# The fourth unit of a layer's first weight blocks, joined to the loop that normalizes the layer's input

**Profile.** The page is one execution under the profiler, slowest core; times in us unless marked ns, Lnnn a source line. Parts: engine busy times, 40 slices in busy tenths (PEclk is TensorE's granted clock), DMA queues, the critical chain, the costliest instruction groups (busy, mean ns, idle before and its releaser), DMA issues.

```text
span 2317.3 us, 39481 instructions
## 1 busy us (share of the span) xinstructions
PE 2249.8 (97%) x14069; PEld 1913.2 (83%) x14069; DVE 1460.8 (63%) x2101; ACT 1016.1 (44%) x1479; POOL 33.5 (1%) x35
## 2 busy tenths in 40 slices
PE   7999999999999999999999999999899999999998
PEld 5888888787777888888788888788789989889997
DVE  4874577776767872777532234776764577857765
ACT  5322234544556332225432234644554456455554
POOL 0000000000000000000000000000000000000000
PEclk9999999999999999999999999999999999999999
DMA  9664555312133653655333425442255644215321
GB/s 338 190 189 122 159 172 173 122 61 73 38 91 109 200 176 107 185 162 150 91 86 92 113 84 153 119 117 76 84 170 166 185 138 146 86 37 165 101 74 55
DMA packets 399399, 298.66 MB, mean 129 GB/s; under 512 B 13343, under 2 KB 361253, under 8 KB 399141
## 3 DMA queue, kind: packets, MB, share of 16 engines
q1 hardware_dynamic: 365322, 231.58, 34.3%
q10 hardware_dynamic: 33946, 65.35, 8.6%
HBM read 295.84 MB, written 1.06 MB: 128 GB/s over the span
## 4 chain that ended last, share of the span: by engine, by line
PE 83%; DVE 9%; ACT 3%; issue 3%; DMA 1%; POOL 0%; DVEq 0%; ACTq 0%; SPq 0%; POOLq 0%
PE banks L1091 24%; PE banks L1092 23%; PE banks L1093 23%; PE banks L1357 2%; ACT wh L1856 1%; DVE wl L2527 1%; DVE uR L2473 1%; DVE yT L2646 1%; PE banks L1191 1%; DVE hT L2651 1%; PE banks L1222 1%; PE banks L1308 1%; PE banks L955 1%; PE banks L1300 1%; PE banks L1039 1%
## 5 line engine op out<-in xcount | busy, mean ns | idle before, releaser
L1091 PE MATMUL banks<-uR,wh 128*128 128x512 f32 (+1 forms) x2368 | 828.2, 350 | 20.4 <-DVE uR L2473 15.6
L1092 PE MATMUL banks<-uR,wh 128*128 128x512 f32 (+1 forms) x2368 | 811.7, 343 | 0.0
L1093 PE MATMUL banks<-uR,wl 128*128 128x512 f32 (+1 forms) x2368 | 811.2, 343 | 0.0
L2527 DVE TENSOR_TENSOR wl<-wraw,wh 128x2048 fp32r<-128x2048 f32 (+2 forms) x202 | 423.8, 2098 | 323.1 <-ACTq L1784 311.8
L1856 ACT ACTIVATE wh<-wraw 128x2048 fp32r<-128x2048 f32 (+4 forms) x208 | 367.0, 1765 | 425.4 <-PE banks L1093 369.8
L1091 PEld LDWEIGHTS banks<-uR,wh 128*128 128x128 f32 x2368 | 449.4, 190 | 95.5 <-issue 21.1
L1093 PEld LDWEIGHTS banks<-uR,wl 128*128 128x128 f32 x2368 | 449.1, 190 | 52.7
L1092 PEld LDWEIGHTS banks<-uR,wh 128*128 128x128 f32 x2368 | 449.7, 190 | 49.2 <-issue 0.5
L1091 PE MATMUL banks<-gR,wh 128*128 128x512 f32 (+1 forms) x704 | 256.8, 365 | 1.5 <-DVEq L2378 1.3
L1092 PE MATMUL banks<-gR,wh 128*128 128x512 f32 (+1 forms) x704 | 255.3, 363 | 0.0
L1093 PE MATMUL banks<-gR,wl 128*128 128x512 f32 (+1 forms) x704 | 255.2, 363 | 0.0
(11 more groups left out here) (345 smaller groups left out, 2390.8 us busy)
## 6 DMA issues: line engine op xcount, KB each, us to landing
wraw<-in_ffn_w_in SPq DMA_DIRECT2D x176, 512.0 KB, 5.2
ada_buf<-in_ada_w ACTq DMA_DIRECT2D x24, 1280.0 KB, 6.0
wraw<-in_w_in SPq DMA_DIRECT2D x56, 512.0 KB, 4.7
wraw<-in_ffn_w_out SPq DMA_DIRECT2D x64, 384.0 KB, 4.2
wraw<-in_ffn_w_out SPq DMA_DIRECT2D x64, 320.0 KB, 4.5
ada_buf<-in_ada_w ACTq DMA_DIRECT2D x24, 768.0 KB, 4.5
wraw<-in_da_w_in SPq DMA_DIRECT2D x24, 512.0 KB, 4.6
wraw<-in_na_w_in SPq DMA_DIRECT2D x24, 512.0 KB, 4.5
```

The source lines that it names most:

```text
L1091: mm(o, a[0], b[0], start=first, stop=False)
L1092: mm(o, a[0], b[1], start=False, stop=False)
L1093: return mm(o, a[1], b[0], start=False, stop=last)
L2527: do(V.tensor_tensor(wl[:, s, 0:n], wraw[:, s, 0:n], wh[:, s, 0:n].bitcast(F32), ALU.subtract), w_lo)
```

**Old kernel.**

| | us |
|---|---|
| runs, median of 3 | 2321.78 (2321.51 to 2324.17) |
| profiled execution, its own time | 2319.09 |
| profiled execution, span | 2317.3 |
| TensorE busy | 2249.8 (97%) |
| VectorE busy | 1460.8 (63%) |
| ScalarE busy | 1016.1 (44%) |

**Computes.**

```
u = _modulate(_rmsnorm(h, g_pre), shift, scale)
a, b = jnp.split(u @ w_in, 2, axis=-1)
y = (jax.nn.silu(a) * b) @ w_out
return h + MACARON_W * gate * _rmsnorm(y, g_post)
```

**Change tried.** In three entries (da, ffn01, ffn10) the second half of block 1's low part moves from behind VectorE's loop into its third round, between low(1) and add(3), and TensorE multiplies chunk 0 of the fourth unit behind chunk 2 of the three others, and chunk 1 behind chunk 3. The other six chunks of the fourth unit follow the loop. In all five entries `together` now makes the fourth unit as well (in na and ffn11 all eight chunks of it behind the loop), so what stood between third and fourth unit, the adaLN turn of ffn10 and ffn11 and two waits for adaLN rows in da and na, comes behind the fourth. The fourth unit of da and na takes bank 7 in place of 5, and the first weighted sum waits for its copy.

```diff
@@ -589,6 +589,7 @@
+        JOINS, JOINED = 2, {"da": 2, "ffn01": 2, "ffn10": 2}
@@ -628,12 +629,12 @@
-            for n in range(-8, -5):
-                take(("unit", n), 6 if n == -6 else n + 10)
+            for n in range(-8, -4):
+                take(("unit", n), n + 12 if n >= -6 else n + 10)
...
-                if i is not None and n >= -5:
-                    take(("unit", n), n + 10 if n < -4 else None)
+                if i is not None and n >= -4:
+                    take(("unit", n))
@@ -656,7 +657,7 @@
-                bank = 6 if m == -6 else m + 10 if m < -4 else turn % 2
+                bank = m + 10 if m < -6 else m + 12 if m < -4 else turn % 2
@@ -1092,12 +1093,22 @@
-            def together(os, ws, rhs, waits, rhs2=None):
+            def together(os, ws, rhs, waits, rhs2=None, joined=0):
+
+                def unit(k, j):
+                    return product_step(os[j], both(ws[j // 2], k, slice(j % 2 * P, j % 2 * P + P)),
+                                        (rhs2 if j >= 2 and rhs2 else rhs)(k), k == 0, k == DC - 1)
 
                 for k in range(DC):
                     pe.wait_ge(u_ready, waits[k])
-                    ins = [product_step(o, both(ws[j // 2], k, slice(j % 2 * P, j % 2 * P + P)), (rhs2 if j == 2 and rhs2 else rhs)(k),
-                                        k == 0, k == DC - 1) for j, o in enumerate(os)]
+                    ins = [unit(k, j) for j in range(3)]
+                    if joined and k == JOINS or not joined and k == DC - 1:
+                        pe.wait_ge(w_lo, tl["w"].up())
+                    if JOINS <= k < JOINS + joined:
+                        unit(k - JOINS, 3)
+                for e in range(joined, DC):
+                    last_ = unit(e, 3)
+                ins.append(last_)
                 return ins
@@ -1157,23 +1168,22 @@
                 ws = first_weights()
-                os = [ga("unit", n) for n in range(-8, -5)]
-                for ins in together(os, ws, lambda k: both(u2, k), [u0 + 2 * (k + 1) for k in range(DC)]):
+                os = [ga("unit", n) for n in range(-8, -4)]
+                for ins in together(os, ws, lambda k: both(u2, k), [u0 + 2 * (k + 1) for k in range(DC)], joined=JOINED["da"]):
                     ins.then_inc(ga_full, 1)
-                w = weights(1, DC, 256)
                 pe.wait_ge(ada_rows, tl["ada"].n)
                 pe.wait_ge(ada_added, tl["ada"].n - 1)
...
-                        if n >= -5 and i in (0, 2, 4):
+                        if n >= -4 and i in (0, 2, 4):
@@ -1216,6 +1226,8 @@
                             if opsum.n:
                                 pe.wait_ge(o_taken, opsum.n)
+                            else:
+                                pe.wait_ge(ga_free[7], GA["unit", -5][1] + 1)
@@ -1257,11 +1269,10 @@
-                os = [unit_bank(m) for m in (-8, -7, -6)]
-                for ins in together([*os[0:2], os[2][:, 0:SEQ]], ws, lambda k: both(u2, k),
+                os = [unit_bank(m) for m in (-8, -7, -6, -5)]
+                for ins in together([*os[0:2], os[2][:, 0:SEQ], os[3][:, 0:SEQ]], ws, lambda k: both(u2, k),
                                     [u0 + 2 * (k + 1) for k in range(DC)], lambda k: both(u2, k, slice(CTX, T))):
                     ins.then_inc(ga_full, 1)
-                w = weights(1, DC, 256)
...
@@ -1291,6 +1302,8 @@
+                        if n == 1:
+                            pe.wait_ge(ga_free[7], NG["unit", -5][1] + 1)
@@ -1690,14 +1703,17 @@
                             if s and first and st != run[0] and not carries:
                                 ada_turn()
                             if first and s == 0:
-                                os = [gbank()[:, 0:T - c0] for a in range(3)]
+                                os = [gbank()[:, 0:T - c0] for a in range(3 if st == run[0] else 4)]
                                 if st == run[0]:
                                     made = head_together(os, u0)
                                 else:
                                     made = together(os, first_weights(), lambda k: both(u2, k, slice(c0, T)),
-                                                    [u0 + len(streams) * (k + 1) for k in range(DC)])
+                                                    [u0 + len(streams) * (k + 1) for k in range(DC)],
+                                                    joined=JOINED.get(st, 0))
                                 for ins in made:
                                     ins.then_inc(gemm_full, 1)
+                                continue
+                            if first and st != run[0]:
                                 continue
@@ -2665,6 +2681,9 @@
                     norm(to, c0, streams, k, rs)
                     if k:
                         low(to, streams, k - 1)
+                    if k == JOINS and to in JOINED:
+                        dve.wait_ge(w_hi, tl["split"].up())
+                        rest_columns(b, 1, w_lo)
                     if k + 1 < DC:
                         add(k + 1)
@@ -2674,8 +2693,9 @@
                 if FILLS.get(st) == 2:
                     ada_add(psum[1] if to in ("da", "na") else psum[7])
-                dve.wait_ge(w_hi, tl["split"].up())
-                rest_columns(b, 1, w_lo)
+                if to not in JOINED:
+                    dve.wait_ge(w_hi, tl["split"].up())
+                    rest_columns(b, 1, w_lo)
```

More of the change, by code:

```diff
@@ L1169, in da_heads @@
                     if i is not None:
-                        if n >= -5 and i in (0, 2, 4):
+                        if n >= -4 and i in (0, 2, 4):
                             w = weights((3 * g + i // 2) % 2, DC, 256)
-                        if n >= -5:
+                        if n >= -4:
                             o = ga("unit", n)
@@ L1274, in na_heads @@
                         ada_turn(psum[slot])
-                    if i is not None and m >= -5:
+                    if i is not None and m >= -4:
                         if m == -4:
```

**After the run.** Change in run time: +0.38%.

The changed kernel takes 2330.66 us (median of 7 runs, 2329.40 to 2331.72), the kernel before 2321.78 beside it (7 runs): a ratio of 1.0038, 95% interval [1.0028, 1.0048], 8.9 us slower. The profiled execution took 2329.40 us, its span is 2327.6. That is 10.3 us over the span of before; the profiled execution of before stood 2.7 us under its median, this one 1.3 under, and 10.3 - 2.7 + 1.3 = 8.9.

The account below looks back on a forecast made before the run. TensorE was taken to bound the kernel (83% of the chain). Terms 0.0 (da) + 1.3 (ffn01) + 4.4 (ffn10) + 2.8 (ffn11) = +8.5 us on the median 2321.78 gave 2330.3 us, range 2325.5 to 2334.0.

Parts of the forecast that it names:

- The insertion: In VectorE's loop, the low part ahead of add(3) makes everything from low(2) on 1.36 us late, bounds 1.22 and 1.5.
- The joined chunks, a draw: In three entries' loops, 1.37 us of TensorE idle time filled against 1.36 us delay: 0.0 us, bounds -0.15 and +0.15.
- What the draw hides, ffn01 +1.3: At ffn01's next weight block, later first units delay its chain, with less cover: +1.3 us, bounds +1.0 and +1.5.
- da 0.0: In da, a stall of about 1 us is absorbed by TensorE's later 1.62 us wait: 0.0 us, bounds 0 and +1.0.
- The turn in ffn10, +4.4: In ffn10, the adaLN turn behind the fourth unit delays VectorE's next low part: +4.4 us, bounds 4.0 and 4.5.
- the clock's fall, a rival at 0.30: In ffn10's new pause TensorE's clock falls, costing 1.3 us more, 2331.6 us in all; chance 0.30.
- The turn in ffn11, +2.8: In ffn11, the turn behind the fourth unit delays low part and a later load: +2.8 us, bounds +1.5 and +2.9.
- a load asked for 2.9 us later lands that much later: In ffn11, the sync queue requests the load after next 2.9 us late, and it lands 2.9 us late.
- The sum: Over da, ffn01, ffn10 and ffn11: 0.0 + 1.3 + 4.4 + 2.8 = +8.5 us, giving 2330.3 us; chance 0.50.
- ScalarE doesn't set the loop's end: Rival: ScalarE sets the end of VectorE's loop, taking up the insertion; +4.5 us, 2326.3 us, chance 0.10.
- nothing was given back behind ffn10: Rival: a later wait takes up the losses of ffn10 and ffn11; sum 0.0, 2321.8 us, chance 0.08.
- the chunks do run in the loop: Rival: the low part comes too late, so TensorE waits in the third chunk; it was given nothing.

Follow-up runs that it names:

- e3: Changed kernel with the adaLN turns of ffn10 and ffn11 put back and no chunks joined, low part still in VectorE's loop: 2325.16 us, ratio 1.0013.
- e1: Changed kernel with the adaLN turns of ffn10 and ffn11 put back ahead of the rest of the fourth unit, chunks still joined: 2321.33 us, ratio 1.0000.
- e4: Changed kernel with the adaLN turns put back, low part moved and two chunks joined in ffn01 only: 2322.25 us, ratio 1.0005.
- e8: Changed kernel with the adaLN turns put back, chunks still joined, and silu's table loaded ahead of ffn01's first unit: 2322.74 us, ratio 1.0003.
- e5: Changed kernel with unread spare matmuls behind the moved turn, 16 in ffn10 and 9 in ffn11: 2329.88 us, ratio 1.0040.
- e10: Repeat of the changed kernel with spare matmuls in the pauses of ffn10 and ffn11, beside the changed kernel itself: 2328.60 us against 2331.39.
- e6: Changed kernel with turns put back and no low part in the loop; seven high-part matmuls fill da's, ffn01's and ffn10's loops: 2319.95 us, ratio 0.9993.
- e2: Changed kernel with nothing joined and the low part behind the loop again, only the turns of ffn10 and ffn11 moved: 2330.05 us, ratio 1.0035.

**Why the prediction was right, point by point.**

- **The insertion**, 1.36 us: measured 1.36, and 1.36 to 1.42 at the entries' ends where nothing pays for it (e3).
- **The joined chunks, a draw**: in ffn01 the fourth unit ends 738.44 + 0.23 = 738.67, 23.95 us behind the first chunk; the prediction had 739.4 - 715.47 = 23.9. Shown from both sides, by e3 and by the change.
- **What the draw hides, ffn01 +1.3**: measured +1.43, +1.40 in e1 and e4. Its chain is the one that was named. ScalarE's table load comes 1.4 us later against the entry, and VectorE's low part with it (737.64 - 714.72 = 22.92, before 736.99 - 715.47 = 21.52). The change's ScalarE timeline has it:

```profile
733.49 1.28 ACT L2268 ACT_TABLE_LOAD   x1 [2.07 <-PE banks L1094]
734.79 0.60 ACT L2268 ACTIVATE half<-banks 128x512 f32<-128x512 f32 x1
```

  The size of the chain's delay was right, the reason given for it not needed: the joined matmuls, which stand ahead of the last chunk, were to make it 1.4 us late, but in e3, which joins none, it is as late (18.75 us). The insertion in VectorE's loop is enough for that; the joined matmuls keep the end of the fourth unit where it was, and so take away the time under which the chain was hidden. TensorE meets the delay in two waits, as the adaLN row that it turns ahead of the block (ScalarE's copy, 0.78 us) is late by the same 1.4. Taking the table load out of that chain gave it back (e8), which shows the chain. The Trainium skill (ScalarE: Activation LUTs, "What ACT_TABLE_LOAD costs") gives 1.28 us for the load and, with a drain, 2.66 us for a switch. Here the load is 1.28 us, the next activation starts 1.30 us after the load's start, and 1.17 to 1.28 us came back: no drain of that size is seen.
- **da 0.0**: measured +0.04 (34.75 against 34.71). The stall is taken up by the wait at the first scores, 0.96 us left of the 1.62 of the earlier trace rows.
- **The turn in ffn10, +4.4**: the block starts 28.50 us behind the entry in place of 24.06, +4.44, by the steps given: fourth unit to 1125.87, turn, add 0.30 us later, low part 1.77 after the add. What the sum left out is the clock's fall, a rival at 0.30: it came in all three profiled executions with this pause, and cost 2.5 us by the spacing of the matmuls (2.2 to 2.4 by e5 and e10), not the 1.3 that the earlier trace rows gave. At 32.94 the clock came back after six matmuls, here after twelve. The Trainium skill (TensorE: Matmul & The Clock Gate, "HAM oscillation — how this bites in real kernels") warns that a wait between bursts of matmuls makes the next burst start at half rate, and the 4.29 us pause, 0.50 behind it, agrees.
- **The turn in ffn11, +2.8**: the size was right (+2.74 at the later low parts, +2.45 at the end) and its cause wrong. The step that failed is the one on the sync queue, "a load asked for 2.9 us later lands that much later". The high part in question waited for TensorE, not for its load, as ScalarE's timeline of the changed kernel says:

```profile
1722.50 1.92 ACT L1872 ACTIVATE wh<-wraw 128x2048 fp32r<-128x2048 f32 x1 [2.49 <-PE banks L1094]
```

  With the clock held up 1.7 us are left (e5; 1.8 in e10), near the lower bound of 1.5 that the prediction gave for a load which doesn't decide; the rest was the clock, behind a pause of 2.54 us for which the prediction saw no row.
- **The sum**: +8.5 predicted; 10.3 in the profiled executions, of which the clock makes some 2.5, less 0.9 from late da; 8.9 by the medians. That 2330.3 met 2330.66 so closely is partly luck: the clock's 2.5 us in ffn10 were left out, late da gave 0.9 back for no reason of the change's, and the profiled execution of before, on whose rows the sum stands, is 2.7 us faster than its median, the one of after only 1.3. The time alone can't tell the forecast (2330.3) from the rival with the clock (2331.6); the traces show that the rival's fall came.
- **The rivals**: ScalarE doesn't set the loop's end (e3: all of the insertion goes through); nothing was given back behind ffn10; the chunks do run in the loop.

**What to carry to other kernels.**

Ahead of moving a piece of work on an in-order engine, list who waits for what stood behind it: here a transpose of 0.27 us, moved behind a unit of 5.5 us, held VectorE's whole queue and was worth all of the measured loss. Filling the idle time of a loop gained here where the fill cost the pacing engine nothing (seven matmuls that needed no low part of the weights gained in two of three entries; six that needed one made in the loop were a draw), and where the next handover had slack: in ffn01, whose next block had 0.2 us to spare, neither filling gained. In e6 the idle time that was filled was also what had absorbed a fall of the clock, so the fall became visible. And time won on the busiest engine can be lost again further on, as in e5 and e10, where it ran into loads that hadn't landed.

**What the runs showed of the hardware that wasn't expected.**

The clock fell behind a shorter pause than in the one row of before with a fall: behind 2.54 us in ffn11, in three of three profiled executions. It also fell at ffn01's entry, behind the same wait of 1.90 us for VectorE, in ten of the twelve profiled executions, but not in that of before and of e3. In both places the matmuls start again at full pace and slow down only 0.5 to 1.5 us later (in ffn11 from 0.12 to 0.21 us apart at 1715.95, 1.1 us after the pause). The entry of ffn01 in the changed kernel, whose first matmul is at 714.72: what TensorE did ahead of the wait, and the window behind it.

```profile
710.86 1.95 PE L884 MATMUL banks<-ada_buf,silu_c 128*32 128x128 f32 x64
...
716.00:718.00 2.00, 2.00 (x6) 1.52 (x6) 2.00 (x3) 1.60 (x4) 0.00 (x0) 0.50 0.00 0
```

Whether the wait or the narrow adaLN products ahead of it (128 by 32) go with the fall isn't shown; in e2 the clock fell at ffn10's entry too, at such products, where no wait of TensorE just ahead was over 0.8 us. In a loop with idle time the fall costs nothing that the traces show, since TensorE waits for VectorE there anyway: ScalarE's table load starts 17.37 us behind ffn01's entry in e2, with the fall and the loop of before, against 17.36 before without one, and 18.78 in the changed kernel against 18.75 in e3 without one. Why two executions are spared stays open.
